# Hybrid attention and conv-MLP trunk: other waits, other fill order and another place for the exponential table at the entry of attention

### Which function is being tuned?

```python
hn = rmsnorm(h, attn_norm[i])
qkv = hn @ w_qkv[i]                                  # 1024 x 2304
aq, ak, av, bq, bk, bv, _rest = jnp.split(qkv, QKV_SPLITS + (QKV_WIDTH,), axis=-1)
ya = sliding_window_sink_attention(...)              # group A: 8 heads, 2 key heads, rope, sinks
# group B, 8 heads of 64: own chunk of 64 tokens and the 8 chunks before
q = rmsnorm(q, q_gain); k = rmsnorm(k, k_gain)
scores = jnp.einsum('bcqhd,bclhd->bchql', qc, kb) * (HEAD_DIM ** -0.5) + bias
probs = jax.nn.softmax(jnp.where(valid, scores, NEG_INF), axis=-1)
yb = jnp.einsum('bchql,bclhd->bcqhd', probs, vb)
h = h + jnp.concatenate([ya, yb], axis=-1) @ w_o[i]
# then a gated conv MLP and a per-layer embedding
```

### What was edited?

The first normed copies (`k_nat` on GpSimd, `q_nat` on VectorE) wait for all but the last two weight slots of the projection in place of all of them; the value copy on GpSimd and the memsets of the bias on VectorE keep the wait for all, now behind those copies. The fills of the first head go k, q, k, q by halves, in banks 4, 5, 6, 7, in place of k, k, q, q in banks 6, 7, 4, 5; each waits for the ScalarE copy of its own bank and no longer for all eight. Scores of the first four token tiles wait for two fills, those from the fifth for four. ScalarE loads the exponential table ahead of the last eight bank copies, and makes the high part of the output projection's second weight slot (`high(O0 + 1)`) after the first two heads.

```diff
@@ fills
+    if kind == "B" and head == 0:
+        return [(x, half, 0) for half in range(2) for x in ("k", "q")]
@@ fill_bank
-            b = (6, 7, 4, 5)[f] if start else (3, 5)[f % 2] if kind == "A" else (5, 6 + hd % 2)[f % 2]
+            b = 4 + f if start else (3, 5)[f % 2] if kind == "A" else (5, 6 + hd % 2)[f % 2]
@@ GpSimd
-                pool.wait_ge(s_w_used, L * SLOTS + O0 + C_USED)
+                pool.wait_ge(s_w_used, L * SLOTS + (O0 - 2 + C_USED))
@@ copies
+                        if first and b == 0:
+                            pool.wait_ge(s_w_used, L * SLOTS + O0 + C_USED)
@@ ScalarE
                 for j in range(3):
                     high(O0 - 2 + j)
+                table(ACT.Exp)
                 for t in range(TT):
                     qkv_bank(0, QCHUNKS - 1, t)
                     nc.scalar.activation(qkv[:, t, QKV - QC:], ps[:, t, 0:QC], ACT.Copy, scale=h_rstd[:, t:t + 1]) \
                         .then_inc(s_qkv_copied, 1)
-                high(O0 + 1)
-
-
-                table(ACT.Exp)
...
                 attend("B", 2, 0, 0, 0, 0, 0, True, False)
+                high(O0 + 1)
@@ VectorE
-                dve.wait_ge(s_w_used, L * SLOTS + O0 + C_USED)
+                dve.wait_ge(s_w_used, L * SLOTS + (O0 - 2 + C_USED))
                 dve.wait_ge(s_q_rstd_ready, L + 1)
...
+                dve.wait_ge(s_w_used, L * SLOTS + O0 + C_USED)
                 for b in range(2):
                     nc.vector.memset(bias[0:HD, b, WIN_B - HD:WIN_B], BIG)
@@ TensorE
-                pe.wait_ge(s_qkv_copied, L * QCHUNKS * TT + QCHUNKS * TT + C_COPIED)
-                settled(pe)
-
@@ fill
+                        if start:
+                            pe.wait_ge(s_qkv_copied, L * QCHUNKS * TT + ((QCHUNKS - 1) * TT + 4 + f + 1 + C_COPIED))
@@ score
-                            own = 4 if kind == "B" or hd == 0 else 2
+                            own = 2 if kind == "B" and first and hd == 0 else 4 if kind == "B" or hd == 0 else 2
                             pe.wait_ge(s_fill_low, L * FILLS + i * fc + (fbase + fill_number(kind, hd) + own))
+                        if t == 4 and kind == "B" and first and hd == 0:
+                            pe.wait_ge(s_fill_low, L * FILLS + i * fc + (fbase + 4))
```

### Where does the old version spend its time?

How to read it: one execution, slowest core, us unless ns; L and a number is a source line. 1 busy time by engine, 2 the same in 40 slices (tenths; PEclk the granted TensorE clock), 3 DMA queues, 4 the chain that set the end, 5 groups by cost and what they waited for, 6 DMA issues and landing times.

```text
span 2707.8 us, 42295 instructions
## 1 busy us (share of the span) xinstructions
PE 2630.7 (97%) x13592; PEld 2252.7 (83%) x13592; DVE 1383.8 (51%) x1985; ACT 1234.0 (46%) x2076; POOL 1266.7 (47%) x801
## 2 busy tenths in 40 slices
PE   8999999989999999999999999999899999999999
PEld 8998988768888878877799989887688888788777
DVE  3114674286665666563331156733866565655633
ACT  4335764365555541113343367733655555311132
POOL 3454320169999942221124442202699999422211
PEclk9999999999999999999999999999999999999999
DMA  4111000312222253221111100003122222522112
GB/s 153 47 46 34 26 4 22 109 55 70 93 77 85 70 196 102 97 70 40 36 42 47 48 26 26 9 17 121 46 75 85 88 82 70 210 93 93 62 40 86
DMA packets 105064, 189.51 MB, mean 70 GB/s; under 512 B 6224, under 2 KB 63952, under 8 KB 104944
## 3 DMA queue, kind: packets, MB, share of 16 engines
q1 hardware_dynamic: 104352, 185.57, 20.6%
q0 software_dynamic: 592, 2.46, 0.3%
HBM read 152.31 MB, written 38.06 MB: 70 GB/s over the span
## 4 chain that ended last, share of the span: by engine, by line
PE 85%; issue 5%; DVE 5%; POOL 2%; ACT 1%; DMA 0%; DVEq 0%; ACTq 0%; SPq 0%; POOLq 0%
PE ps L1802 15%; PE ps L1804 15%; PE ps L1803 15%; PE ps L2093 8%; PE ps L2090 8%; PE ps L2092 8%; PE ps L1938 5%; PE ps L1891 3%; PE ps L1919 3%; PE ps L1868 2%; PE ps L1778 1%; POOL ring_four L811 1%; POOL w_hl L691 1%; DVE x_four L1588 0%; DMA h<-in_x 0%
## 5 line engine op out<-in xcount | busy, mean ns | idle before, releaser
L691 POOL TENSOR_TENSOR w_hl<-w_raw,w_hl 128x1024 fp32r<-128x1024 f32 x128 | 310.4, 2426 | 1005.6 <-ACT w_hl L848 1005.6
L848 ACT ACTIVATE w_hl<-w_raw 128x1024 fp32r<-128x1024 f32 x128 | 135.8, 1061 | 805.5 <-PE ps L1804 801.0
L1802 PE MATMUL ps<-w_hl,xT 128*128 128x384 f32 (+1 forms) x1280 | 461.9, 361 | 0.4
L1803 PE MATMUL ps<-w_hl,xT 128*128 128x384 f32 (+1 forms) x1280 | 461.1, 360 | 0.0
L1804 PE MATMUL ps<-w_hl,xT 128*128 128x384 f32 (+1 forms) x1280 | 461.1, 360 | 0.0
L1709 DVE TENSOR_TENSOR h<-ps,h 128x512 f32<-128x512 f32 x352 | 241.2, 690 | 195.8 <-PE ps L1804 195.8
L1802 PE MATMUL ps<-w_hl,act 128*128 128x512 f32 x704 | 278.5, 396 | 3.8 <-POOL w_hl L691 3.3
L1804 PE MATMUL ps<-w_hl,act 128*128 128x512 f32 x704 | 278.1, 395 | 0.0
L1803 PE MATMUL ps<-w_hl,act 128*128 128x512 f32 x704 | 278.1, 395 | 0.0
L1802 PEld LDWEIGHTS ps<-w_hl,xT 128*128 128x128 f32 x1280 | 240.1, 188 | 24.7 <-DVE xT L1354 1.6
L1804 PEld LDWEIGHTS ps<-w_hl,xT 128*128 128x128 f32 x1280 | 240.1, 188 | 23.5
(11 more groups left out here) (228 smaller groups left out, 5891.9 us busy)
## 6 DMA issues: line engine op xcount, KB each, us to landing
raw_a<-in_w_up SPq DMA_DIRECT2D x22, 1024.0 KB, 5.5
raw_g<-in_w_up SPq DMA_DIRECT2D x22, 1024.0 KB, 5.1
act_rows<-hc_a SPq DMA_DIRECT2D x44, 512.0 KB, 2.7
w_raw<-in_w_down SPq DMA_DIRECT2D x44, 512.0 KB, 4.5
act_raw<-act_rows SPq DMA_DIRECT2D x44, 512.0 KB, 5.9
w_raw<-in_w_qkv SPq DMA_DIRECT2D x48, 384.0 KB, 3.2
w_raw<-in_w_o SPq DMA_DIRECT2D x16, 512.0 KB, 3.8
h_spill<-h SPq DMA_DIRECT2D x16, 512.0 KB, 2.7
```

Source lines behind the costliest of these rows:

```text
L691: nc.gpsimd.tensor_tensor(w_hl[:, slot % 2, 1, :], w_raw[:, slot % 2, :], w_hl[:, slot % 2, 0, :].bitcast(F), ALU.subtract) \
L848: nc.scalar.activation(w_hl[:, slot % 2, 0, :], w_raw[:, slot % 2, :], ACT.Copy) \
L1802: nc.tensor.matmul(dst, lhs[:, k, 0, cols], wh, start=first, stop=False)
L1803: nc.tensor.matmul(dst, lhs[:, k, 0, cols], wl, start=False, stop=False)
```

### What were the times without the change?

| what | value |
|---|---|
| time, median of 3 runs | 2708.32 us (2706.1 to 2709.61) |
| profiled execution: its own time, and its span | 2709.58 us, 2707.8 us |
| granted TensorE clock, mean | 0.994 |
| PE busy | 2630.7 us (97%) |
| DVE, POOL, ACT busy | 1383.8, 1266.7, 1234.0 us (51, 47, 46%) |
| chain that ended last | PE 85%, issue 5%, DVE 5%, POOL 2%, ACT 1% |
| layer 2, start of the last projection matmul seen, and of the first scores | 1571.85 us, 1580.01 us |
| the bias loads of the first two heads, median from issue to landing | 2.8 us, four issues from 228.52 us |

### Faster or slower?

Run time stayed within half a per cent, down by 0.28%.

With the change the kernel took 2697.98 us (median of 20 runs, 2691.08 to 2709.4). The kernel before took 2704.72 us in 20 runs beside them (2700.13 to 2712.3). The ratio is 0.9972, with a 95% interval of 0.9961 to 0.9984: faster by 7.6 us of 2704.72 us, somewhere from 4.3 to 10.5 us (the two medians themselves lie 6.7 us apart). The median of the first three of the 20 runs after, which is the metric of the prediction, is 2693.49 us. In a second comparison, on another occasion, the ratio was 0.9964 (0.9951 to 0.9977), which is 9.8 us.

The account below looks back on a forecast made before the run. TensorE sets the time, idle at attention's entry behind a GpSimd, ScalarE and VectorE chain. Gaining 4.2 us, less about a third of 1.05 us, leaves 3.9 us a layer: 2708.3 - 2 x 3.9 = 2700.5 us, range 2697.5 to 2704.5.

Parts of the forecast that it names:

- Bound: TensorE waits at the entry for a chain through GpSimd, ScalarE and VectorE: Between projection end near 224.6 us and first scores at 232.38 us, TensorE has only 16 short transposes and otherwise waits.
- The normed keys are ready near 222 us: At layer 1's entry, removing GpSimd's 5.10 us wait after 219.8 us readies the keys, so transposes start at projection end.
- The next bound is ScalarE's last bank copy: Layer 1's entry: copy ends at 225.2 us, first two low parts at 227.5 us, so scores start 4.9 us earlier.
- VectorE must finish four low parts before the first bias addition: At the entry, the four end near 229 us against 232.3 us before; the chain behind the scores gains some 4.2 us.
- The bias load is issued about 3 us earlier: At the entry, the load should land at about the same time as the chain needs it, possibly a little late.
- The moved weight copy costs a third of its 1.05 us: Among attention's exponentials, the copy takes 1.05 us of ScalarE in each layer, of which TensorE feels about a third.
- the sum of 7.8 us: Total gain forecast over both layers' entries: some 3.9 us a layer, counted twice, taken off 2708.3 us.
- The sum takes everything outside the two entries as it stood in the runs of before: Rest of the kernel: the forecast subtracts only 2 x 3.9 us from 2708.3 us, with no term for anything else.
- The range of 7 us around one number: Whole kernel time: 2700.5 us, range 2697.5 to 2704.5; chance 0.85 of faster by over 0.2%, 0.12 within, 0.03 slower.

### Why was the prediction right about the entry and missed the clock?

The main cause of the measured gain is the shorter chain between the last product of the projection and the first bias addition. It shrank from 8.70 and 8.45 us to 4.62 and 4.64 us, 7.9 us over the two layers, and the measured ratios give 7.6 us (4.3 to 10.5) and, in a second comparison, 9.8 us (6.2 to 13.3). TensorE's clock adds a smaller part just behind the entry. The table has two marks in us from the end of the projection, layer 1 / layer 2, each from one profiled execution: the first bias addition, and the start of the third head's key transposes, by which everything won or lost at the entry is complete.

| kernel | first bias addition | third head's key transposes | gain at the latter, both layers | ratio of times |
|---|---|---|---|---|
| before | 8.70 / 8.45 | 27.31 / 27.52 | | |
| before, with the earlier normed copies alone | 7.61 / 7.61 | 27.18 / 27.26 | 0.4 | 0.9992 |
| before, with those and ScalarE's part | 6.16 / 6.17 | 25.38 / 25.21 | 4.2 | 0.9987 |
| after, without the earlier normed copies | 8.56 / 8.51 | 27.78 / 27.82 | -0.8 | 1.0009 |
| after, without ScalarE's part | 6.94 / 6.96 | 26.84 / 27.29 | 0.7 | 0.9992 |
| before, with idle transposes in the gap | 8.45 / 8.45 | 26.30 / 26.33 | 2.2 | 1.0017 |
| after | 4.62 / 4.64 | 22.45 / 23.89 | 8.5 | 0.9972 |
| after, once more | 4.68 / 4.62 | 22.52 / 23.85 | 8.5 | 0.9964 |

ScalarE's part is the table load ahead of the last bank copies and the weight copy moved behind two heads.

- **Bound: TensorE waits at the entry for a chain through GpSimd, ScalarE and VectorE.** Right. The chain gives way only when all its links are moved. With the earlier normed copies alone the first bias addition came 0.8 to 1.1 us earlier; with ScalarE's part as well, 2.3 to 2.5 us; with the order and banks of the fills on top, 3.8 to 4.1 us. With everything but the earlier copies it came 0.1 us earlier in layer 1 and 0.1 us later in layer 2, and the kernel took as long as before (ratio 1.0009, 0.9995 to 1.0024).
- **The normed keys are ready near 222 us, behind a weight slot of GpSimd that ends at 219.8 us.** Right, with room to spare: 1.92 us of key copy in place of 2.78 us, done at 220.8 us, 2.9 us before the projection ended.
- **The next bound is ScalarE's last bank copy, then two high and two low parts: scores 4.9 us earlier.** Right: 4.75 us. The first high part began 0.03 us after the last bank copy (224.29 against 223.68 + 0.58 us).
- **VectorE must finish four low parts before the first bias addition: 4.2 us.** Right in the mechanism: the addition started right behind the last low part (228.27 against 227.48 + 0.76 us), and the gain was 4.08 and 3.81 us. But the figures given for it, low parts that end at 232.3 us before and near 229 us after, differ by 3.3 us. The 4.2 us come out only against the first bias addition of before, at 233.26 us, which waited another 0.93 us for the scores; that wait is gone after.
- **The bias load is issued about 3 us earlier.** Right: it was issued 0.85 us after the end of the projection in place of 3.96 us, and took 2.8 us to landing as before.
- **The moved weight copy costs a third of its 1.05 us.** Too high: TensorE felt none of it. ScalarE's lead over before fell from 5.8 us to 5.41 us at the next exponential and was back at 5.78 us one copy later. In that part of attention ScalarE has idle time enough to take it in. That the sum of 7.8 us came so close to the 7.9 us of the marks is in part luck: it counted 4.2 us a layer where 4.08 and 3.81 us came, and took off 0.3 us a layer for a copy that cost nothing.
- **The sum takes everything outside the two entries as it stood in the runs of before, at one clock and one pace.** This is the step that failed: it puts the clock and the pace at nothing, without a reason. Of the 18.5 us between the two profiled executions only 7.9 us are the shorter chain. Another 3.8 us are the projection of layer 2, which took 203.8 us in one and 199.95 us in the other, and 6.8 us lie in the rest; the granted clock, over the whole kernel, was 0.994 and 0.998. The clock is also part of the entry. From the first bias addition to the third head's key transposes TensorE took 17.8 us in all four profiled entries with a granted clock of 1.00 there, and 19.0 to 19.3 us in the seven with 0.91. After the change layer 1 was one of the four and layer 2 one of the seven, so that the entries gained 4.9 and 3.6 us and not twice the same. With all but ScalarE's part the first bias addition came 3.2 us earlier over both layers, but at a clock of 0.86 and 0.84 behind it 0.7 us was left.
- **The range of 7 us around one number, taken from three runs of 2706.1 to 2709.61 us.** Too confident, for the same reason. The median of the first three runs after is 2693.49 us, 4.0 us under the range of 2697.5 to 2704.5 us. Twenty runs of before span 12 us and have their median at 2704.72 us, 3.6 us below that of the three; twenty of after span 18 us, with a median of 2697.98 us, just inside the range. Two things go with that spread. One is the granted clock, which differed between runs from 0.992 to 0.999: over the 20 runs after the time falls by 2.5 us for each 0.001 of it (correlation -0.79). The other is the pace of the projection, 199.9 or 203.8 us a layer. The change of 7.8 us was forecast well, but the absolute time was known less well than the range said.

Whether the change also raises the clock of the whole kernel, beyond shortening the chain, stays open. The mean over its runs was 0.9960 and 0.9950, against 0.9936 for before beside the latter. Those 0.0014 would be worth 3.4 us by the slope above, and 0.7 us by that of the 19 runs of before themselves (0.5 us for each 0.001). Filling the gap of the old kernel with idle transposes kept the clock full at both entries of the profiled execution and brought the third head forward by 2.2 us over the two layers; yet over 12 runs, at a mean clock of 0.9950, the kernel was not faster (ratio 1.0017, 1.0004 to 1.0030), and why is open.

The Trainium skill, in "ScalarE: Activation LUTs", section "What ACT_TABLE_LOAD costs", puts a switch of table at about 1283 ns for the load and 1380 ns for a drain. The trace agrees with the load (1.28 us) and not with the drain: the next instruction, on the warm-up column, starts 0.01 us behind the load, and the first bank copy at 217.84 us, 1.40 us after the load began. The measurement decides: the table took 1.4 us of ScalarE here, hidden while TensorE was still at the projection.

### What carries over to other kernels?

At a stage boundary, write down the chain through all engines from the last product of one stage to the first of the next, with the time that each engine is free. Moving one link gains only up to the next engine that is busy with something else; here it took the wait, the table load and the order of the halves together, and the wait alone gave 0.4 us of 8.5 us. Put work that ScalarE does at the boundary (a table load, a copy for a later stage) either where the engine still waits for TensorE, or deep in a stage where it has idle time. And when a change is worth 0.3%, read its size from marks inside the trace: single executions of one kernel differed here by up to 18 us. Put one mark where the work behind the boundary has its usual pace again, because a lower clock in the next 20 us can take back what was gained at the boundary, as it did here without ScalarE's part.

### What did the runs show of the hardware?

- The projection ran at one of two paces for a whole layer, at a granted clock that the profile gives as 1.00 in both. Products of 384 columns start every 0.1736 us or every 0.1769 us (199.94 and 203.76 us over 1,152 of them). Of eight profiled executions three had the slow pace in layer 1, three in layer 2 and two in neither, with the change and without it. What sets it is not known. Here is before in layer 2, slow, over a stretch that after passes in fewer microseconds:

```profile
1554.36 0.34 PE L1804 MATMUL ps<-w_hl,xT 128*128 128x384 f32 x1
1554.54 0.34 PE L1802 MATMUL ps<-w_hl,xT 128*128 128x384 f32 x1
1554.71 0.34 PE L1803 MATMUL ps<-w_hl,xT 128*128 128x384 f32 x1
1554.89 0.34 PE L1804 MATMUL ps<-w_hl,xT 128*128 128x384 f32 x1
```

- A lower clock in attention is expensive. In the execution with the two waits alone, the clock averaged 0.94 over layer 1's attention, and that took 208.33 us from the first bias addition on, against 198.97 us after, at 1.00. Just behind the entry the price can be read within one execution of the changed kernel: from the first bias addition to the third head's key transposes it took 17.82 us in layer 1, at 1.00, and 19.26 us in layer 2, at 0.91 (once more 17.83 and 19.22 us). With all but ScalarE's part it was 19.9 and 20.3 us, at 0.86 and 0.84.
- TensorE stood still for 3.19 us ahead of the first transposes both before the change and with all but the earlier normed copies. In the former the first eight then took 1.09 us, at the full clock, and the clock fell later (in layer 1 the second eight took 1.54 us, in layer 2 1.04 us); in the latter all sixteen ran at half (four in 0.96 to 1.11 us), in both layers.
- The key copy on GpSimd took 2.78 us while VectorE made the query copy beside it, and 1.92 us alone. The Trainium skill, in "SBUF — State Buffer", section "SBUF: two separate sides", says that the two engines share a pair of ports that one of them holds for a whole instruction, also where VectorE's operation has two SBUF inputs, as the query copy has. The trace agrees: the key copy took 0.86 us longer, near the 1.02 us for which the query copy (1.23 us, begun 0.21 us earlier) was still at work when it started.
